# An encoder layer on eight cores: weight chunks in pairs with padded 16 KB rows, no landing gate, and a new order of the first units

## The edit

The weights are stored as pairs of chunks: 128 rows of 16 KB, each followed by 64 unused floats, so that rows stand 16640 B apart; one load brings a pair into two neighbouring slots. The last four chunks stay single. The ring has 12 slots instead of 13, and the wait for an earlier load to land is gone; only free slots hold a load back. Both parts of x are loaded first. The units begin with kv, then qb, and qa, ka, the first gates and va alternate; what VectorE, ScalarE and TensorE do with them moves along. x is turned back to token rows after the last gate. Tiles in SBUF get other addresses, and the operations themselves stay the same.

```diff
 NARROW = 128
-RAW = 13
+RAW = 12
+SINGLES = 4
+PAD = 64
 X_LOADS = 2
 TAIL_PIECES = 2
-LEAD = 4
 ACCS = 4
 MISC = 4
 
 
 def stream_plan():
 
-    units = [("qb", KT, N), ("qb", KT, N), ("qa", KT, N), ("qa", KT, N), ("kv", KT, N)]
-    for name in ("ka", "ka", "va", "va"):
-        units += [("gates", KT, N), (name, KT, N)]
-    units += [("gates", KT, N)] * FB
+    units = [(name, KT, N) for name in ("kv", "qb", "qb", "qa", "ka", "qa", "ka", "gates", "va", "gates", "va")]
+    units += [("gates", KT, N)] * (2 * FB - 2)
     units += [(name, NA_W // P, N) for _ in range(FB) for name in ("branch_a", "branch_b")]
     units += [("out", KT, N)] * FB
     units += [("ffn_in", KT, N)] * (2 * FP)
...
-LOADS = [("x", 0), ("w", 0), ("w", 1), ("w", 2), ("x", 1)] + [("w", c) for c in range(3, CHUNKS)]
+LOADS = [("x", 0), ("x", 1)] + [("w", c) for c in range(CHUNKS)]
 EARLY = 8
+PAIRED = CHUNKS - SINGLES
 FOLDS = KT.bit_length() - 1
...
-        raw_landed = [sem(f"raw_landed{i}") for i in range(RAW)]
+        x_landed = [sem(f"x_landed{i}") for i in range(X_LOADS)]
+        raw_landed = [sem(f"raw_landed{i}") for i in range(RAW // 2)]
+        single_landed = [sem(f"single_landed{i}") for i in range(SINGLES - 1)]
         tail_landed = [sem(f"tail_landed{i}") for i in range(TAIL_PIECES)]
...
         @block.sync
         def _(sp):
-            def load(n):
-                kind, which = LOADS[n]
-                slot = n % RAW
-                if n >= RAW:
-                    before, done = LOADS[n - RAW]
-                    if before == "x":
-                        sp.wait_ge(x_squared, done + 2)
-                        sp.wait_ge(x_scaled, done + 2)
-                        sp.wait_ge(x_copied, 1)
-                    else:
-                        sp.wait_ge(chunk_used, done + 1)
-                if n >= EARLY:
-
-                    sp.wait_ge(raw_landed[(n - LEAD) % RAW], 16 * ((n - LEAD) // RAW + 1))
-                if kind == "x":
-                    sp.dma_start(raw[:, slot], (x_win, x_rest)[which][:]).then_inc(raw_landed[slot], 16)
-                elif which < CHUNKS - 1:
-                    sp.dma_start(raw[:, slot], weights[which]).then_inc(raw_landed[slot], 16)
+            def slot_free(n):
+                if n < RAW:
+                    return
+                before, done = LOADS[n - RAW]
+                if before == "x":
+                    sp.wait_ge(x_squared, done + 2)
+                    sp.wait_ge(x_scaled, 3)
+                    sp.wait_ge(x_copied, 1)
+                else:
+                    sp.wait_ge(chunk_used, done + 1)
+
+            def load_x(which):
+                sp.dma_start(raw[:, slot_of("x", which)], (x_win, x_rest)[which][:]).then_inc(x_landed[which], 16)
+
+            def load_pair(c):
+                slot = slot_of("w", c)
+                slot_free(LOADS.index(("w", c + 1)))
+                sp.dma_start(raw[:, slot:slot + 2].rearrange("p s n -> p (s n)"), weight_pairs[c // 2][:, 0:2 * SUBS * N]).then_inc(
+                    raw_landed[slot // 2], 16)
+
+            def load_single(c):
+                slot = slot_of("w", c)
+                slot_free(LOADS.index(("w", c)))
+                source = weight_singles[c - PAIRED]
+                if c < CHUNKS - 1:
+                    sp.dma_start(raw[:, slot], source).then_inc(single_landed[c - PAIRED], 16)
                 else:
                     for i in range(TAIL_PIECES):
-                        sp.dma_start(raw[:, slot, tail_cols(i)], weights[which][:, tail_cols(i)]).then_inc(tail_landed[i], 16)
-
-            load(0)
+                        sp.dma_start(raw[:, slot, tail_cols(i)], source[:, tail_cols(i)]).then_inc(tail_landed[i], 16)
+
+            load_x(0)
             sp.dma_start(gcols[:], gain_cols[:]).then_inc(gcols_landed, 16)
-            for n in range(1, EARLY):
-                load(n)
+            load_x(1)
+            for c in range(0, EARLY, 2):
+                load_pair(c)
             for dst, src in loads:
                 sp.dma_start(dst, src).then_inc(consts_landed, 16)
-            for n in range(EARLY, len(LOADS)):
-                load(n)
+            for c in range(EARLY, PAIRED, 2):
+                load_pair(c)
+            for c in range(PAIRED, CHUNKS):
+                load_single(c)
 
             sp.wait_ge(y_ready, 1)
...
-            for u in (u_qb, u_qb + 1, u_qa, u_qa + 1):
+            for u in (u_qb, u_qb + 1):
                 move_down(u)
-            for b in range(FB):
-                act.wait_ge(tok_turned, b + 1)
-                nc.scalar.copy(h[:, block_cols(b)], bank[0:OWN, MISC + b]).then_inc(tok_kept, 1)
-            gate_sum(0)
...
-            for i in range(5, 2 * FB):
+            gate_opens(2)
+            for i in range(3, 2 * FB):
                 gate_sum(i)
                 gate_opens(i)
+            for b in range(FB):
+                act.wait_ge(tok_turned, b + 1)
+                nc.scalar.copy(h[:, block_cols(b)], bank[0:OWN, MISC + b]).then_inc(tok_kept, 1)
...
-                    pe.wait_ge(raw_landed[slot_of("w", n)], 16 * (LOADS.index(("w", n)) // RAW + 1))
+                    if n < PAIRED:
+                        place = LOADS.index(("w", n - n % 2))
+                        pe.wait_ge(raw_landed[place % RAW // 2], 16 * (place // RAW + (place % RAW > 0)))
+                    else:
+                        pe.wait_ge(single_landed[n - PAIRED], 16)
                     products(n, TILES[n]).then_inc(chunk_used, 1)
...
-            stream_to(ENDS[0] - 1)
+            stream_to(ENDS[u_kv] - 1)
             sum_squares(OWN_X)
-            stream_to(ENDS[1])
             sum_squares(WIN_X)
             sum_squares(REST_X)
...
-            stream_to(ENDS[u_qa])
+            stream_to(ENDS[unit("qa", 0)])
             pe.wait_ge(x_var_set, 2)
-            pe.wait_ge(x_copied, 1)
             pe.wait_ge(consts_landed, CONSTS)
-            for b in range(FB):
-                for i in range(SUBS):
-                    ins = turn(bank[0:OWN, MISC + b, i * P:(i + 1) * P], own_x[:, SUBS * b + i], P)
-                ins.then_inc(tok_turned, 1)
-
-            stream_to(ENDS[unit("gates", 0)])
             pe.wait_ge(kb_step, 12)
-            pe.wait_ge(tok_kept, FB)
...
+            stream_to(ENDS[unit("gates", 2 * FB - 1)])
+            pe.wait_ge(x_copied, 1)
+            pe.wait_ge(att_kept, 2)
+            for b in range(FB):
+                for i in range(SUBS):
+                    ins = turn(bank[0:OWN, MISC + b, i * P:(i + 1) * P], own_x[:, SUBS * b + i], P)
+                ins.then_inc(tok_turned, 1)
+
             for b in range(FB):
                 stream_to(ENDS[u_br + 2 * b + 1] + (1 if b < FB - 1 else 3))
+                pe.wait_ge(tok_kept, b + 1)
...
-    between = [part for n, cols in enumerate((c_ka, c_va)) for i, own in enumerate(chunks(win[:, cols]))
-               for part in (flat(gates[2 * n + i]), flat(own))]
+    w_qa, w_ka, w_va = (chunks(win[:, cols]) for cols in (c_qa, c_ka, c_va))
+    between = [flat(part) for part in (w_qa[0], w_ka[0], w_qa[1], w_ka[1], gates[0], w_va[0], gates[1], w_va[1])]
     weights = np.concatenate(
-        [flat(chunks(win[:, cols])) for cols in (c_qb, c_qa, kv)] + between + [flat(gates[4:])]
+        [flat(chunks(win[:, cols])) for cols in (kv, c_qb)] + between + [flat(gates[2:])]
         + [flat(branches), flat(chunks(np.asarray(w_out)[0])), flat(np.stack([ffn_in[:FP], ffn_in[FP:]], axis=1)),
...
-        "weights": weights,
+        "weight_pairs": np.pad(weights[:PAIRED].reshape(-1, 2, P, SUBS * N).transpose(0, 2, 1, 3).reshape(-1, P, 2 * SUBS * N),
+                               ((0, 0), (0, 0), (0, PAD))),
+        "weight_singles": lay(weights[PAIRED:]),
```

More of the change, by code:

```diff
@@ L193, in build @@
         rest_s = at("rest_s", Z + 24, [P, KT, REST])
-        att_s = at("att_s", Z + 76, [P, 2 * HEADS, OWN])
+        att_s = at("att_s", Z + 68, [P, 2 * HEADS, OWN])
         mix_s = at("mix_s", Z + 8, [P, KT, OWN])
@@ L197, in build @@
         h_s = at("h_s", Z, [P, KT, OWN])
-        x_sq = [at("own_sq", Z + 56, [P, KT, OWN]), at("win_sq", Z + 40, [P, KT, WIN]), at("rest_sq", Z + 48, [P, KT, REST])]
+        x_sq = [at("own_sq", Z + 52, [P, KT, OWN]), at("win_sq", Z + 40, [P, KT, WIN]), at("rest_sq", Z + 60, [P, KT, REST])]
         OWN_X, WIN_X, REST_X = range(3)
-        own_x = at("own_x", Z + 80, [P, KT, OWN])
+        own_x = at("own_x", Z + 72, [P, KT, OWN])
         kbv = at("kbv", Z + 40, [P, 2, N])
-        ka = at("ka", Z + 44, [P, NA_W])
+        ka = at("ka", Z + 60, [P, NA_W])
         va = at("va", Z + 48, [P, NA_W])
-        qa = at("qa", Z + 52, [OWN, NA_W])
-        qb = at("qb", Z + 56, [OWN, NA_W])
-        gates = at("gates", Z + 60, [OWN, 2, D])
+        qa = at("qa", Z + 64, [OWN, NA_W])
+        qb = at("qb", Z + 4, [OWN, NA_W])
+        gates = at("gates", Z + 52, [OWN, 2, D])
         kb_g = at("kb_g", Z + 44, [P, 2, KV_W])
@@ L213, in build @@
```

(123 more changed lines are left out.)

32 lines of the change are left out of this document (2 added, 30 removed).

## The computation

```python
proj = rmsnorm(h, g_pre_mix) @ w_in
qa, ka, va, qb, kb, vb, gate_a, gate_b = jnp.split(proj, offs, axis=-1)
qb = axial_rope(rmsnorm(qb, g_q)); kb = axial_rope(rmsnorm(kb, g_k))
ya = neighbourhood_attention(qa, ka, va, rpb) @ w_branch_a
yb = gqa_attention(qb, kb, vb) @ w_branch_b
mix = (jax.nn.sigmoid(gate_a) * ya + jax.nn.sigmoid(gate_b) * yb) @ w_out
h = h + rmsnorm(mix, g_post_mix)
g, u = jnp.split(rmsnorm(h, g_pre_ffn) @ w_ffn_in, 2, axis=-1)
h = h + rmsnorm((jax.nn.silu(g) * u) @ w_ffn_out, g_post_ffn)
h = h + rmsnorm(jax.nn.sigmoid(h @ w_ple_gate) * (p_l @ w_ple), g_ple)
```

## Where the time went without the edit

| what | value |
|---|---|
| median of 3 runs | 812.9 us |
| runs | 814.83, 811.21, 812.9 us |
| the profiled execution's own time | 813.31 us |
| its span, slowest core (core 3) | 811.5 us |
| spans of all cores | 802.7 to 811.5 us |
| median span of cores 0 to 3, of cores 4 to 7 | 810.8, 803.9 us |
| TensorE busy | 568.6 us (70%) |
| VectorE, ScalarE, GpSimd busy | 115.7, 91.7, 24.2 us |
| moved by DMA | 266.08 MB, 328 GB/s over the span |

### Profiler output for the unedited kernel

How to read it: one execution, slowest core, us unless ns; L and a number is a source line. 1 busy time by engine, 2 the same in 40 slices (tenths; PEclk the granted TensorE clock), 3 DMA queues, 4 the chain that set the end, 5 groups by cost and what they waited for, 6 DMA issues and landing times.

```text
span 811.5 us, 5859 instructions; the slowest of 8 cores (802.7 to 811.5 us)
## 1 busy us (share of the span) xinstructions
PE 568.6 (70%) x2366; PEld 181.5 (22%) x2366; DVE 115.7 (14%) x180; ACT 91.7 (11%) x175; POOL 24.2 (3%) x27
## 2 busy tenths in 40 slices
PE   3478999999666677686666666666667666666774
PEld 1123444444111121221111111111111111111213
DVE  2160121210002211310110110100100000000314
ACT  2101011100311111211010100100000000000302
POOL 4230000000000000000000000000000000000000
PEclk9799999999999999899999999999999999999998
DMA  8999999999999999999999999999999999999994
GB/s 266 321 322 342 342 332 341 331 332 335 327 334 331 339 336 335 338 340 337 341 329 333 336 336 339 327 341 340 334 339 330 333 333 332 338 340 340 336 329 128
DMA packets 37603, 266.08 MB, mean 328 GB/s; under 512 B 4348, under 2 KB 4860, under 8 KB 5448
## 3 DMA queue, kind: packets, MB, share of 16 engines
q1 hardware_dynamic: 37496, 265.45, 97.8%
q10 hardware_dynamic: 80, 0.26, 0.1%
HBM read 265.17 MB, written 0.52 MB: 327 GB/s over the span
## 4 chain that ended last, share of the span: by engine, by line
DMA 91%; issue 7%; PE 1%; SPq 0%; DVE 0%; DVEq 0%; ACT 0%; POOLq 0%; POOL 0%
DMA raw<-weights 88%; DMA raw<-x_rest 2%; PE bank L894 1%; SPq L388 0%; DVE out_t L848 0%; DVEq L181 0%; SPq L384 0%; DVE ffn L602 0%; ACT shift L458 0%; POOLq L181 0%; POOL n_rstd L440 0%; SPq L394 0%; SPq L386 0%; ACT junk L540 0%; DVE n_var L768 0%
## 5 line engine op out<-in xcount | busy, mean ns | idle before, releaser
L894 PE MATMUL bank<-raw,h_s 128*64 128x512 f32 (+1 forms) x928 | 202.9, 566 | 105.3 <-DMA raw<-weights 104.5
L894 PE MATMUL bank<-raw,own_s 128*64 128x512 f32 x384 | 94.4, 632 | 41.5 <-DMA raw<-weights 41.5
L894 PE MATMUL bank<-raw,hid_s 128*64 128x512 f32 x352 | 86.6, 615 | 46.6 <-DMA raw<-weights 46.6
L894 PEld LDWEIGHTS bank<-raw,h_s 128*64 128x64 f32 x928 | 56.7, 138 | 243.4 <-DMA raw<-weights 179.2
L458 ACT COPY shift<-bank 64x512 f32<-64x512 f32 (+1 forms) x61 | 34.1, 561 | 573.9 <-PE bank L894 573.8
L889 PE MATMUL bank<-raw,win_s 128*128 128x512 f32 x160 | 72.3, 595 | 1.3 <-DMA raw<-weights 1.3
L894 PEld LDWEIGHTS bank<-raw,own_s 128*64 128x64 f32 x384 | 26.1, 143 | 104.0 <-issue 55.1
L894 PEld LDWEIGHTS bank<-raw,hid_s 128*64 128x64 f32 x352 | 21.6, 137 | 110.7 <-DMA raw<-weights 84.1
L894 PE MATMUL bank<-raw,att_s 128*64 128x512 f32 x128 | 31.0, 605 | 17.8 <-DMA raw<-weights 17.8
L894 PE MATMUL bank<-raw,mix_s 128*64 128x512 f32 x128 | 32.2, 633 | 13.6 <-DMA raw<-weights 13.6
L889 PEld LDWEIGHTS bank<-raw,win_s 128*128 128x128 f32 x160 | 30.0, 190 | 39.1 <-issue 36.8
(11 more groups left out here) (144 smaller groups left out, 232.3 us busy)
## 6 DMA issues: line engine op xcount, KB each, us to landing
raw<-weights SPq DMA_DIRECT2D x249, 1024.0 KB, 12.5
raw<-x_win SPq DMA_DIRECT2D x1, 1024.0 KB, 6.9
raw<-x_rest SPq DMA_DIRECT2D x1, 1024.0 KB, 17.7
raw<-weights SPq DMA_DIRECT2D x2, 512.0 KB, 10.7
rope_kt<-rope_k SPq DMA_DIRECT2D x1, 256.0 KB
bias<-rpb_rows SPq DMA_DIRECT2D x1, 256.0 KB
y<-out_t SPq DMA_DIRECT2D x1, 256.0 KB, 2.9
y<-out_t ACTq DMA_DIRECT2D x1, 256.0 KB, 2.9
```

What stands on the lines that cost most here:

```text
L894: ins = nc.tensor.matmul(bank[half, acc_bank(a), 0:width], stationary[NAMES[u]][:, k], moving, start=k < 2, stop=ends)
```

## Measured

Change in run time: -0.67%.

The changed kernel took 808.81 us (median of 22 runs, 806.38 to 817.92) against 814.2 us of the kernel before (22 runs on the same chip). The ratio is 0.9933, with a 95% interval from 0.9913 to 0.9952: faster by 5.4 us. The profiled execution took 808.78 us. Its spans are 801.5 to 807.0 us, 804.3 on average over the eight cores, where the profile of before has 807.0 on average (806.0, 810.2, 811.4, 811.5, 803.1, 806.0, 802.7, 804.8). So the average core gained 2.7 us and the slowest 4.5.

A forecast was written before the change was run, and what follows sets the result against it. The prediction took the weight stream to bound the kernel. Against 11 us from a higher rate and 1 us in the opening, with doubt that the rate had room, it took 9 us off 812.9: 804 us, range 788 to 820.

The forecast's parts named there:

- the stream of weights bounds the kernel, so the time hangs on the rate: Whole kernel: weight loads are 88% of the chain that ended last, DMA share 0.99 at 336 GB/s from 220 to 790 us.
- a deeper queue alone should bring little, longer rows may make each byte cheaper: Weight loads: engines already always full; longer rows at a pitch no power of two might give 341 for 336 GB/s.
- term of 11 us: Weight stream from 55 to 790 us: 341 for 336 GB/s, guessed to save 11 us over 735 us.
- The 1 us in the opening: Opening, 20 to 55 us at 321 GB/s: a queue not held back may recover 1 us.
- the new order, the late turn of x and 12 slots lie off the path as long as slots come free in time: Order of units, turn of x and ring: expected to cost no time, with some 10 MB still on order.
- the end after the last load stays as it is: End of the kernel, after the last weight load: claimed unchanged, so no time gained or lost there.
- with 10 MB on order the streams disturb each other and the rate falls to 321 GB/s: Whole weight stream: 321 GB/s throughout adds 34 us, 847 us; chance 0.16 for slower by over 0.5%.
- the 9 us: Whole kernel: the total saving forecast, taken off 812.9 us.

## Review

### Why the prediction was right, and where its steps missed

The main cause of the 5.4 us is the length of the rows. With 16 KB rows the same bytes come in about half the packets (19,784 for 37,496), and a core takes in more while its 16 DMA engines are always busy. On one chip, the stretch past 220 us ran at 339.4 and 338.5 GB/s with 8 KB rows (old and new order of units) and at 342.5 with 16 KB rows in either order, 0.9 to 1.2% more. On the chip of the comparison it was 336.6 before and 339.1 after. Neither a deeper queue nor larger loads do this: 16 KB rows with 4 MB on order ran as fast as with 11, and pairs of chunks in 8 KB rows, as deep and as large, ran at the old rate.

- The step "the stream of weights bounds the kernel, so the time hangs on the rate" held. The DMA share past 220 us is 1.00 before and after (the 0.99 that the prediction gave for it is the clock's column, which changes nothing), although SyncE now waits 592.7 us for TensorE to free slots and the chain of waits puts 20% on TensorE.
- The step "a deeper queue alone should bring little, longer rows may make each byte cheaper" held, but the pitch that it named with them does nothing: without the padding the 16 KB rows ran at 342.8 GB/s, with the queue held to 4 MB at 342.3. The kernel before without its wait for landing was 0.42% slower.
- The term of 11 us, 5 GB/s more over the 735 us from 55 to 790, was more than twice too large. The average core gained 0.6 GB/s from 55 to 220 us (336.5 to 337.1) and 2.5 past 220 us: 165 x 0.6 / 337 + 570 x 2.5 / 339 = 0.3 + 4.2 = 4.5 us. The 1 us in the opening did not come (325.9 GB/s before, 326.6 after, from 20 to 55 us). That the time fell by 5.4 us is partly luck: in the two profiled executions the average core gained 2.7 us and the slowest, which is timed, 4.5, because the slower cores gained most (past 220 us cores 1 to 3 took in 4 to 6 GB/s more, cores 6 and 7 nothing).
- The step "the new order, the late turn of x and 12 slots lie off the path as long as slots come free in time" missed in part. In the profiled execution on the chip of the comparison slots did come free. On another chip the whole change measured 1.0002 [0.9970, 1.0034] of the kernel before, the rows alone, in the old order, 0.9955 [0.9933, 0.9977]. TensorE starts at 17 to 19 us there instead of 11 to 12, with the rows alone as well, since both parts of x and a pair of 2 MB are loaded before its first product. But the new order then begins with the heaviest unit, and TensorE works without a gap; with the rows alone it was busy 7 of 10 us. Where its granted clock stays near 1.00 it catches up; where it is held at 0.81, between its levels of 1.2 and 2.4 GHz (0.5 and 1.0), it does not, and the stream stops for want of slots. A run of the change without padding had both on one chip at once: a core held at 0.81 took in 280 GB/s from 150 to 185 us and ended at 808.5 us, one at 1.00 took in 344 and ended at 794.2. The old order is not immune: in the kernel before without its wait for landing, a core held at 0.81 from 55 to 185 us took in 316 GB/s from 150 to 185 us and 295 from there to 220, its neighbours at 1.00 334 or more. Over all traces a clock of 0.80 to 0.83 from 30 to 150 us was met on 12 of 48 cores in the new order and on 2 of 32 in the old. The chip of the comparison is not free of it: in the slowest of the 22 executions, 817.9 us, cores 2 and 3 had a mean clock of 0.83 and spans of 811.7 and 816.1 us, the others at most 805.7. That the order is what brings the clock down is argued from these counts, not shown.
- The step "the end after the last load stays as it is" missed. On core 3 the stream was 2.9 MB ahead at 785 us, worth 8.7 us, but the span was 4.5 us shorter: when the last pair had landed TensorE had 12.34 us to work without a wait, before 3.71. About 1.7 of these 8.6 us go to a clock granted at 0.50 for the first of them (16 products of a pair took 5.34 us at a mean clock of 0.68 and 3.65 at 1.00), the rest to work left over when the pair had landed. With the last 12 chunks single no core had more than 6.88 us left, and the time was 2 us lower than with variants that had 4, within the uncertainty; what the end costs in time stays open.
- The rival "with 10 MB on order the streams disturb each other and the rate falls to 321 GB/s" did not come about: with 8 KB rows and no wait for landing the rate past 220 us was 339.5 GB/s.

So 804 us was forecast and 808.8 measured: the direction and its reason were right, and 5.4 of the 9 us came, from a rate term more than twice too large and two steps, on the order and on the end, that missed. What the order keeps of the gain shows in the spans of the cores over the executions on the other chip: the average core fell from 800.4 us to 798.2 with the whole change and to 796.4 with the rows alone, while the slowest core moved from 1.5 us above the average to 3.5 and 2.7. On the chip of the comparison the kernel before has the spans of one execution only, so the same is not shown there.

The Trainium skill, "DMA: Bandwidth & Descriptors", section "Why small descriptors are slow (HBM only)", gives a fixed overhead of about 3 cycles per packet beside one cycle for 32 bytes. By that, as an estimate, 8 KB would cost 256 + 3 cycles and 16 KB 512 + 3, so longer rows would gain 0.6%. The traces agree in direction and show a little more: 0.7% on the chip of the comparison (336.6 to 339.1 GB/s) and 0.9 to 1.2% on the other.

### What to carry to other kernels

When a stream of loads keeps the DMA engines always busy, ask for the length of the contiguous rows before the depth of the queue: here 16 KB for 8 KB rows raised the rate by about 1%, and 11 MB for 4 MB on order did not raise it. When a change of layout comes with a new order of work, time each alone on the same chip, and look at the spans of all cores, as the slowest is timed; here the rows alone won 0.45% on a chip where rows and order together won nothing that can be measured. A wait for slots that fills the chain costs nothing as long as the DMA share stays at 1.00; the share, not the chain, says when it starts to.

### What the hardware showed that was not expected

- TensorE's granted clock was held at 0.81 of full speed over whole stretches in which it worked without a gap, on some cores and not on others of the same run: in the run without padding cores 0 and 1 had 0.85 from 55 to 220 us and cores 4 and 5 had 0.98 to 0.99. The median product with the window's tokens took 698 ns there instead of 592. The Trainium skill, "TensorE: Matmul & The Clock Gate", section "Seeing it yourself", tells of a peak-current limit that takes the clock of a whole die to 13/16, which is 0.81. The figure agrees; in this run cores 4 and 5 had 0.98 to 0.99 from 55 to 220 us while cores 6 and 7, of the same die, had 0.85, so the measurement, which decides, shows it on pairs of cores and not on a whole die. In the kernel before without its wait for landing, cores 2 and 3 were held at 0.81 from 55 to 185 us beside cores 0 and 1 of their die at 1.00.
- The chips differ by more than the change is worth: the unchanged kernel took 814.2, 802.9 and 803.7 us on three of them, with 336.6 GB/s past 220 us on the first and 339.4 on the third.
